# Four norms of a 1024-wide layer pair: VectorE sums the squared chunks while their projection still runs, and the matrix of ones on TensorE takes two or three chunks in place of eight

## The chip, the cores and the metric

The kernel runs on one core of one Trainium2 chip. The metric is the device time of one execution in microseconds (us); lower is better. Beside it stands one profiled execution, whose span runs from its first to its last instruction.

## The reference

Two transformer layers in a row, on one sequence of S = 256 tokens with D = 1024 features, all in float32. Cut to what matters here:

```python
def rms_norm(x, gain):
    y = x * lax.rsqrt(jnp.mean(x * x, axis=-1, keepdims=True) + 1e-6)
    return y * gain

# first layer
mix = concat([rms_norm(o_sb, g_grp_sb), rms_norm(o_mla, g_grp_mla)]) @ w_o
x = x + rms_norm(mix, g_post_mix)                        # norm "postmix"
u = causal_depthwise_conv(rms_norm(x, g_pre_ffn) @ w_up) # norm "preffn"
f = (gelu(gate) * val) @ w_down
x = x + rms_norm(f, g_post_ffn)                          # norm "postffn"
e = p @ w_ple
g = sigmoid(rms_norm(x, g_ple_gate) @ w_ple_gate + b)    # norm "plegate"
x = x + rms_norm(g * e, g_post_ple)                      # norm "postple"
# second layer
xn = rms_norm_2(x, norm_mix)                             # norm "mix2"
...
h = x + merged @ w_out
hn = rms_norm_2(h, norm_ffn)                             # norm "ffn2"
return h + (silu(hn @ w_gate) * (hn @ w_up)) @ w_down
```

Each norm needs, for every token, the sum of 1024 squares.

## The kernel before, in words

Activations lie transposed: features on the 128 partitions, tokens along a row. A 1024-wide activation is eight chunks of 128x256 numbers. The sum of squares of a token therefore runs over partitions and over the eight chunks. ScalarE squares each chunk into `SQ[:, c, :]` and raises `sq_ready`; `stat(name, chunks)` on TensorE (line 640) multiplies each of the eight chunks with a 128x128 matrix of ones in float32 and accumulates them in one PSUM tile, so every partition gets the sum. Every such product is two MATMUL records in the profile, so eight chunks are x16. Then `root` on ScalarE (line 1033) takes the square root into RTT, and `inverse_root` on VectorE (line 1502) the reciprocal into RS or RSF. `residual` on VectorE (lines 1588 to 1595) scales, adds to X, and makes the low halves HA of the next operand (line 1522) in between.

The weights are a stream of tiles of eight 128x128 blocks. Each weight and each activation is split into a high and a low half, and a block is three matmuls (lines 578, 579 and 580) of 128x256. A weight tile is prepared in two steps, up to six tiles ahead of its use: `weights` on ScalarE rounds raw to whi (line 1014), and then VectorE (line 1494) or GpSimd (line 561), a fixed one of the two for each tile, computes wlo = raw - whi. `ahead(o)` on ScalarE and VectorE stands behind the work for output o and prepares what may be prepared once o is finished. Of the tiles behind the projections here VectorE has those that follow `("wo", 1)`, `4`, `6`, `7`; `("down", 2)`, `6`; `("gate", 2)`, `5`; `("wout", 1)`, `3`, `4`, `6`, `7`. GpSimd has the others.

Every engine executes its list in the order in which the program writes it, and a wait on a semaphore holds everything behind it on that engine. The order around the four norms:

- **postmix.** TensorE: `wo` 0 to 7, `stat("postmix")`, `memk` 0 to 3, `stat("preffn")`, `up`. VectorE: for each m, wait for product `("wo", m)` and `ahead`; then `inverse_root`, `residual`. ScalarE for each m: square (line 1026), copy to Y (line 1058), `ahead`.
- **postffn.** TensorE: `down` 0 to 7, `ple` 0 and 1, `stat("postffn")`, `ple` 2 to 7, `stat("plegate")`, `gate`. VectorE and ScalarE over `down` as over `wo`; ScalarE takes the outputs of `down` in pairs, since two share a bank.
- **postple.** TensorE: `gate` 0 to 7, `stat("postple")`, five eighths of `memv`, `stat("mix2")`, the rest of `memv`, `kv2`. VectorE for m of 0 to 8: scale the product of `gate` m into Y (line 1834), `ahead`, then the product of chunk m - 1 with the embedding (line 1839), which ScalarE squares. `memv` starts when `root` has read the bank of `stat("postple")`.
- **ffn2.** TensorE: `wout` 0 to 7, `stat("ffn2")`, `up2`. VectorE for each m: add the product to X (line 2089), `ahead`, and the low half of chunk m - 1 (line 1522); ScalarE: square and high half of chunk m, `ahead`.

The lines of `stat` that the change touches, and the end of the ffn2 loop on VectorE:

```python
for i in range(len(chunks)):
    pe.wait_ge(sq_ready, SQ0[name] + i + 1)
    last = nc.tensor.matmul(dst[:, 0:w], mat[:, :], chunks[i][:, 0:w], start=i == 0, stop=...)
...
for m in range(8):                       # VectorE, ffn2
    wait_product(dve, o)
    nc.vector.tensor_tensor(X[:, m, :], product(o)[:, 0:S], X[:, m, :], ALU.add)
    ahead(o)
    if m:
        x_low("hf", "norm_ffn_2", (m - 1,))
wait_freed(dve, ("wout", 7))
x_low("hf", "norm_ffn_2", (7,))
```

Of the kernel before, what the change touches and what calls it, by code (L numbers as in the profile page):

```python
# [12 lines left out]
ALU = mybir.AluOpType  # L13
# [4 lines left out]
S = 256  # L18
# [236 lines left out]
def bases(pairs):  # L255

    out, c = {}, 0
    for name, n in pairs:
        out[name] = c
        c += n  # L260
    return out
# [5 lines left out]
         ("preffn", 8), ("memk0", 1), ("memk1", 1), ("postffn", 8), ("plegate", 8), ("postple", 8), ("mix2", 8), ("ks", 2), ("kw", 2),  # L267
         ("q0", 2), ("q1", 2), ("qm0", 2), ("qm1", 2), ("kc", 1), ("lnvar", 4), ("ffn2", 8)]
SQ0 = bases(NORMS)
RT_ORDER = ["h1", "qlat", "kvlat", "mem", "osb", "omla", "postmix", "preffn", "memk0", "memk1", "postffn", "plegate",  # L270
            "postple", "mix2", "ks", "kw", "q0", "q1", "qm0", "qm1", "kc", "lnvar", "ffn2"]
RT = {n: i for i, n in enumerate(RT_ORDER)}
TN0 = bases([("h1", 4), ("ql", 1), ("kvl", 1), ("mem", 4), ("xn2", 4)])
# [7 lines left out]
def program(nc, stream, xT, memT, pT, pos, consts, w2, out):  # L281
    ctx = ExitStack()
    with ctx:
        def sb(name, shape, dt=F32):
            return ctx.enter_context(nc.sbuf_tensor(name, shape, dt))

        def sem(name):
            return ctx.enter_context(nc.semaphore(name))
# [8 lines left out]
        SQ = sb("SQ", [P, DC, S])  # L297
# [87 lines left out]
        sq_ready = sem("sq_ready")  # L385
# [48 lines left out]
        schain = sem("schain")  # L434
        pchain = sem("pchain")
        stored = sem("stored")

        def split_wait(eng, n):

            eng.wait_ge(lo_vector if lo_on_vector(n) else lo_pool, LO_COUNT[n])  # L440

        def product(o):
            k = BANK[o]
            if k < NBANK:
                return PROD[:, k, :]
            if k == NBANK:
                return OP[:, :]
            at = (k - 4) % 2 * 512 + o[1] % 2 * S
            return (SC if k < 6 else TP)[:, at:at + S]

        def wait_product(eng, o):
            last = last_block(o)
            if last is not None and last % BPT == BPT - 1:
                eng.wait_ge(w_used, last // BPT + 1)
            else:
                eng.wait_ge(y_done, Y_COUNT[o])

        def free(o):
            return y_free[BANK[o]]

        def wait_freed(eng, o):

            if o in FREE_COUNT:
                eng.wait_ge(y_free[BANK[o]], FREE_COUNT[o])
            else:
                eng.wait_ge(rt_ready, RT[o[1]] + 1)
# [8 lines left out]
        def end_tile(o):  # L475

            last = last_block(o)
            return -1 if last is None else (last + 1) // BPT - 1
# [86 lines left out]
        def _(pe):  # L565
            def begin(o):
                if PREV[o] is not None:
                    wait_freed(pe, PREV[o])
                return product(o)
# [60 lines left out]
            def stat(name, chunks, mat=ones, wide=False):  # L630

                dst = begin(("stat", name))
                if wide:
                    pe.wait_ge(sq_ready, SQ0[name] + dict(NORMS)[name])
                    nc.tensor.matmul(dst, mat[:, :], chunks, start=True, stop=True).then_inc(y_done, 1)
                    return
                for i in range(len(chunks)):
                    pe.wait_ge(sq_ready, SQ0[name] + i + 1)
                    w = 2 * CMP if name == "kc" else S
                    last = nc.tensor.matmul(dst[:, 0:w], mat[:, :], chunks[i][:, 0:w], start=i == 0,  # L640
                                            stop=i == len(chunks) - 1)
                last.then_inc(y_done, 1)
# [255 lines left out]
            for name, kv in (("cmpk", 0), ("cmpv", 1)):  # L898

                dst = begin((name, 1))[0:2 * CMP, 0:S]  # L900
                pe.wait_ge(a_lo, SP0["bk"] + kv + 1)
                for c in range(16):
                    n, i = divmod(POS[FIRST[name] + 2 * c], BPT)
# [573 lines left out]
        def _(dve):  # L1477
            done = {"lo": 0, "links": 0}

            def link(ins):  # L1480

                done["links"] += 1
                ins.then_inc(vchain, 1)
                dve.wait_ge(vchain, done["links"])

            def weights(upto):

                while done["lo"] < min(upto, NTILES):
                    n = done["lo"]
                    done["lo"] += 1  # L1490
                    if not lo_on_vector(n):
                        continue
                    dve.wait_ge(hi_done, n + 1)
                    nc.vector.tensor_tensor(wlo[:, n % NSPLIT, :], raw[:, n % NRAW, :],  # L1494
                                            whi[:, n % NSPLIT, :].bitcast(F32), ALU.subtract).then_inc(lo_vector, 1)

            def ahead(o):
                weights(end_tile(o) + 1 + NSPLIT)

            def inverse_root(name, width=S, dst=RS):  # L1500
                dve.wait_ge(rt_ready, RT[name] + 1)
                nc.vector.reciprocal(dst[:, 0:width], RTT[:, RT[name] % 2, 0:width]).then_inc(rs_ready, 1)  # L1502
                dve.wait_ge(rs_ready, RT[name] + 1)

            def rs2():
                return RS[:, 0:S].unsqueeze(1).to_broadcast((P, 2, S))

# [11 lines left out]
            def low(H, name, c, src, gain=1.0, base=0):  # L1519

                dve.wait_ge(a_hi, SP0[name] + c + 1)
                nc.vector.scalar_tensor_tensor(out=H[:, base + c, S:2 * S], in0=src, scalar=gain,  # L1522
                                               in1=H[:, base + c, 0:S].bitcast(F32), op0=ALU.mult,
                                               op1=ALU.subtract).then_inc(a_lo, 1)
# [58 lines left out]
            def residual(name, gain=None, split=None):  # L1583


                for c in range(0, 8, 2):
                    if gain is None:
                        link(nc.vector.tensor_tensor(SQ[:, c:c + 2, :], Y[:, c:c + 2, :], rs2(), ALU.mult))
                    else:
                        for k in range(c, c + 2):  # L1590
                            ins = nc.vector.scalar_tensor_tensor(
                                out=SQ[:, k, :], in0=Y[:, k, :], scalar=CV[:, COL[gain] + k:COL[gain] + k + 1],
                                in1=RS[:, 0:S], op0=ALU.mult, op1=ALU.mult)
                        link(ins)
                    nc.vector.tensor_tensor(X[:, c:c + 2, :], X[:, c:c + 2, :], SQ[:, c:c + 2, :],
                                            ALU.add).then_inc(x_ready, 1)
                    if split and c:
                        x_low(*split, (c - 2, c - 1))
                if split:
                    x_low(*split, (6, 7))  # L1600

            def x_low(name, gain, chunks):
                for k in chunks:
                    low(HA, name, k, X[:, k, :], CV[:, COL[gain] + k:COL[gain] + k + 1])
# [147 lines left out]
            for m in range(8):  # L1752
                wait_product(dve, ("wo", m))
                ahead(("wo", m))
            inverse_root("postmix")
            residual("postmix", split=("ffn", "g_pre_ffn"))
            for m in range(4):
# [40 lines left out]
            for j in range(FC):  # L1798
# [16 lines left out]
                if j in MEMK_AT:  # L1815
                    i = MEMK_AT[j]
# [4 lines left out]
            for m in range(8):  # L1821
                wait_product(dve, ("down", m))
                ahead(("down", m))
            ahead(("ple", 1))
            inverse_root("postffn")
            residual("postffn", split=("ph", "g_ple_gate"))
# [3 lines left out]
            for m in range(9):  # L1830
                if m < 8:
                    o = ("gate", m)
                    wait_product(dve, o)
                    nc.vector.tensor_tensor(Y[:, m, :], product(o)[:, 0:S], RSF[:, :], ALU.mult).then_inc(
                        free(o), 1)
                    ahead(o)
                if m:
                    dve.wait_ge(gate_tanh, m)
                    nc.vector.scalar_tensor_tensor(out=Y[:, m - 1, :], in0=G1[:, (m - 1) % 2, 0, :], scalar=1.0,
                                                   in1=EE[:, m - 1, :], op0=ALU.add, op1=ALU.mult).then_inc(  # L1840
                        ge_ready, 1)
            inverse_root("postple")
            residual("postple", "g_post_ple")

# [241 lines left out]
            for m in range(8):  # L2086
                o = ("wout", m)
                wait_product(dve, o)
                nc.vector.tensor_tensor(X[:, m, :], product(o)[:, 0:S], X[:, m, :], ALU.add).then_inc(free(o), 1)
                ahead(o)  # L2090
                if m:
                    x_low("hf", "norm_ffn_2", (m - 1,))
            wait_freed(dve, ("wout", 7))
            x_low("hf", "norm_ffn_2", (7,))

            wait_freed(dve, ("gate", 7))
# [161 lines left out]
```

## Time and profile before

| | us |
|---|---|
| three runs | 962.84, 969.40, 970.59 |
| median of the runs | 969.40 |
| the profiled execution, device time | 968.41 |
| its span, first to last instruction | 966.7 |
| outside the span (968.41 - 966.7) | 1.7 |

Durations below come from the profiled execution, which lies 1.0 us under the median of the runs. Its mean granted TensorE clock is 0.952 of full speed. TensorE (PE) is busy for 93% of the span, VectorE (DVE) for 71%, ScalarE (ACT) for 53%, GpSimd (POOL) for 33%. In the trace PEld is TensorE's loading of weights, and SPq the queue that issues the DMAs.

### The profile page before, as it was taken

Reading aid. Unit: us, or ns where it says so; the run is one execution under the profiler, and the core shown is the slowest. Engines: PE = TensorE matmul, PEld = TensorE weight load, DVE = VectorE, ACT = ScalarE, POOL = GpSimd, SP = SyncE. Lnnn points to the kernel's source line nnn. Section 1 sums busy time; section 2 is a strip of 40 time slices with the busy share of each in tenths; the row PEclk is TensorE's granted clock in tenths of the full one; section 3 lists DMA queues with packets and bytes.
Section 4 is the critical chain, followed back from the end, with each engine's and each line's share of the span. In section 5 each row is a group of like instructions: output and inputs, shape, how many; then the busy total and the mean of one; then the engine's idle time right before and its main releaser. Section 6 shows DMA issues by size and latency. Waiting matters only on the chain.

```text
span 966.7 us, 16928 instructions
## 1 busy us (share of the span) xinstructions
PE 897.8 (93%) x6718; PEld 855.5 (88%) x6718; DVE 683.5 (71%) x986; ACT 511.3 (53%) x926; POOL 318.4 (33%) x150
## 2 busy tenths in 40 slices
PE   3997779999999998899999899999997999999998
PEld 3995669999999998787988789888996999999998
DVE  7857752899889994757889878844677476666573
ACT  5467445654565566765755654446344544444441
POOL 3644103122333323262655732222343223223220
PEclk8999789999999998999999999988898999999999
DMA  5834004354565654350755532221354456656641
GB/s 188 282 111 153 22 1 115 105 185 140 169 215 171 202 182 152 103 178 29 237 173 158 204 100 85 69 66 66 109 154 131 135 159 195 187 176 183 189 153 44
DMA packets 54078, 137.18 MB, mean 142 GB/s; under 512 B 6000, under 2 KB 24816, under 8 KB 53872
## 3 DMA queue, kind: packets, MB, share of 16 engines
q1 hardware_dynamic: 54000, 136.11, 44.5%
q8 instruction: 53, 0.87, 0.4%
q14 instruction: 25, 0.20, 0.1%
HBM read 135.03 MB, written 1.05 MB: 141 GB/s over the span
## 4 chain that ended last, share of the span: by engine, by line
PE 75%; DVE 16%; ACT 5%; issue 4%; DMA 0%; DVEq 0%; SPq 0%; ACTq 0%
PE PROD L578 14%; PE PROD L579 14%; PE PROD L580 14%; PE OP L763 3%; PE SC L719 3%; DVE wlo L1494 3%; DVE RS L1502 2%; PE PROD L640 2%; PE OP L578 2%; PE OP L580 2%; PE OP L579 2%; PE SC L578 2%; PE SC L579 2%; PE SC L580 2%; PE TP L580 2%
## 5 line engine op out<-in xcount | busy, mean ns | idle before, releaser
L561 POOL TENSOR_TENSOR wlo<-raw,whi 128x1024 fp32r<-128x1024 f32 x124 | 314.6, 2543 | 624.6 <-ACT whi L1014 624.5
L578 PE MATMUL PROD<-HA,whi 128*128 128x256 f32 x1096 | 320.4, 292 | 15.7 <-DVE HA L1522 8.8
L579 PE MATMUL PROD<-HA,wlo 128*128 128x256 f32 x1096 | 315.6, 288 | 0.0
L580 PE MATMUL PROD<-HA,whi 128*128 128x256 f32 x1096 | 315.3, 288 | 0.0
L1014 ACT ACTIVATE whi<-raw 128x1024 fp32r<-128x1024 f32 x252 | 261.6, 1050 | 46.5 <-PE PROD L580 22.6
L1494 DVE TENSOR_TENSOR wlo<-raw,whi 128x1024 fp32r<-128x1024 f32 x128 | 186.8, 1463 | 96.2 <-ACT whi L1014 96.0
L578 PEld LDWEIGHTS PROD<-HA,whi 128*128 128x128 f32 x1096 | 216.6, 198 | 18.8 <-DVE HA L1522 9.4
L579 PEld LDWEIGHTS PROD<-HA,wlo 128*128 128x128 f32 x1096 | 216.4, 197 | 0.6 <-issue 0.5
L580 PEld LDWEIGHTS PROD<-HA,whi 128*128 128x128 f32 x1096 | 215.9, 197 | 0.0
L1776 DVE SCALAR_TENSOR_TENSOR YC<-Y,CV,YC 128x255 f32<-128x255 f32 x88 | 66.9, 762 | 2.2 <-ACT YC L1208 0.7
L1502 DVE RECIPROCAL RS<-RTT 128x256 f32<-128x256 f32 (+2 forms) x18 | 42.8, 2379 | 20.7 <-ACT RTT L1033 20.7
L578 PE MATMUL SC<-ACTS,whi 128*128 128x256 f32 x176 | 51.3, 292 | 4.8 <-DVE ACTS L1522 3.8
L640 PE MATMUL PROD<-SQ,ones 128*128 128x256 f32 (+1 forms) x160 | 41.4, 408 | 13.4 <-ACT SQ L1026 13.4
L578 PE MATMUL OP<-HA,whi 128*128 128x256 f32 x184 | 53.0, 288 | 0.2 <-DVE HA L1522 0.2
L579 PE MATMUL OP<-HA,wlo 128*128 128x256 f32 x184 | 52.1, 283 | 0.0
L580 PE MATMUL OP<-HA,whi 128*128 128x256 f32 x184 | 52.1, 283 | 0.0
L579 PE MATMUL SC<-ACTS,wlo 128*128 128x256 f32 x176 | 51.0, 290 | 0.0
L580 PE MATMUL SC<-ACTS,whi 128*128 128x256 f32 x176 | 50.9, 289 | 0.0
L578 PE MATMUL PROD<-HB,whi 128*128 128x256 f32 x160 | 47.0, 294 | 3.8 <-DVE HB L1522 3.7
L578 PE MATMUL TP<-ACTS,whi 128*128 128x256 f32 x176 | 49.8, 283 | 0.0
L579 PE MATMUL TP<-ACTS,wlo 128*128 128x256 f32 x176 | 49.8, 283 | 0.0
L580 PE MATMUL TP<-ACTS,whi 128*128 128x256 f32 x176 | 49.8, 283 | 0.0
(319 smaller groups left out, 1724.0 us busy)
## 6 DMA issues: line engine op xcount, KB each, us to landing
raw<-stream SPq DMA_DIRECT2D x208, 512.0 KB, 3.8
raw<-stream SPq DMA_DIRECT2D x136, 128.0 KB, 2.4
raw<-stream SPq DMA_DIRECT2D x8, 384.0 KB, 3.1
raw<-stream SPq DMA_DIRECT2D x8, 256.0 KB, 3.1
X<-xT SPq DMA_DIRECT2D x2, 512.0 KB, 4.7
E<-memT SPq DMA_DIRECT2D x1, 1024.0 KB, 5.9
out<-X SPq DMA_DIRECT2D x8, 128.0 KB, 2.0
PX<-pT SPq DMA_DIRECT2D x1, 256.0 KB, 3.9
```

What stands on the lines that cost most here:

```text
L561: nc.gpsimd.tensor_tensor(wlo[:, n % NSPLIT, :], raw[:, n % NRAW, :], whi[:, n % NSPLIT, :].bitcast(F32), ALU.subtract).then_inc(lo_pool, 1)
L578: nc.tensor.matmul(dst, wh, hi, start=start, stop=False, skip_group_check=True)
L579: nc.tensor.matmul(dst, wl, hi, start=False, stop=False, skip_group_check=True)
L580: last = nc.tensor.matmul(dst, wh, lo, start=False, stop=stop, skip_group_check=True)
L640: last = nc.tensor.matmul(dst[:, 0:w], mat[:, :], chunks[i][:, 0:w], start=i == 0, stop=i == len(chunks) - 1)
L719: last = nc.tensor.matmul(SC[:, at:at + kw], a, b, start=True, stop=kind == "mem", skip_group_check=True)
L763: last = nc.tensor.matmul(OP[:, j * dv:(j + 1) * dv], PT[0:w, i * P:(i + 1) * P], v, start=kb == 0, stop=kb == nkb - 1, skip_group_check=True)
L1014: nc.scalar.activation(whi[:, n % NSPLIT, :], raw[:, n % NRAW, :], ACT.Copy).then_inc(hi_done, 1)
L1494: nc.vector.tensor_tensor(wlo[:, n % NSPLIT, :], raw[:, n % NRAW, :], whi[:, n % NSPLIT, :].bitcast(F32), ALU.subtract).then_inc(lo_vector, 1)
L1502: nc.vector.reciprocal(dst[:, 0:width], RTT[:, RT[name] % 2, 0:width]).then_inc(rs_ready, 1)
L1776: ins = nc.vector.scalar_tensor_tensor(out=y[:, shift:S], in0=src[:, 0:S - shift], scalar=CV[:, at:at + 1], in1=y[:, shift:S], op0=ALU.mul ...
```

## The change

A new semaphore `sq_summed`, and on VectorE a function `sum_squares(name, c)` that adds squared chunks into chunk 0 of SQ. For postmix, postple and ffn2 chunks 0 to 6 are summed, for postffn chunks 0 to 5. TensorE then waits for `sq_summed` and multiplies chunk 0 (the sum) and the chunks that are left: two products for the three norms, three for postffn. The sums per norm are two adds of two chunks (128x512 numbers), one add of 128x256, and, where seven chunks are summed, one more of 128x256. The calls are written into VectorE's list behind the `ahead` of the named outputs. `link` makes VectorE wait for the instruction just issued.

```diff
+SUMMED = {"postmix": 7, "postffn": 6, "postple": 7, "ffn2": 7}
...
+        sq_summed = sem("sq_summed")
...
-                for i in range(len(chunks)):
+                summed = SUMMED.get(name, 0)
+                if summed:
+                    pe.wait_ge(sq_summed, list(SUMMED).index(name) + 1)
+                    nc.tensor.matmul(dst[:, 0:S], mat[:, :], chunks[0], start=True, stop=False)
+                for i in range(summed, len(chunks)):
                     pe.wait_ge(sq_ready, SQ0[name] + i + 1)
...
+            def sum_squares(name, c):
+
+                if c == 7 and SUMMED[name] < 7:
+                    return
+                dve.wait_ge(sq_ready, SQ0[name] + c)
+                if c == 7:
+                    nc.vector.tensor_tensor(SQ[:, 0, :], SQ[:, 0, :], SQ[:, 6, :], ALU.add).then_inc(sq_summed, 1)
+                    return
+                link(nc.vector.tensor_tensor(SQ[:, 0:2, :], SQ[:, 0:2, :], SQ[:, c - 2:c, :], ALU.add))
+                if c == 6:
+                    ins = nc.vector.tensor_tensor(SQ[:, 0, :], SQ[:, 0, :], SQ[:, 1, :], ALU.add)
+                    if SUMMED[name] == 6:
+                        ins.then_inc(sq_summed, 1)
+                    else:
+                        link(ins)
...
             for m in range(8):
                 wait_product(dve, ("wo", m))
                 ahead(("wo", m))
+                if m in (4, 6, 7):
+                    sum_squares("postmix", m)
...
                 wait_product(dve, ("down", m))
                 ahead(("down", m))
+                if m in (5, 7):
+                    sum_squares("postffn", m - 1)
...
                                                    in1=EE[:, m - 1, :], op0=ALU.add, op1=ALU.mult).then_inc(
                         ge_ready, 1)
+                if m in (5, 7, 8):
+                    sum_squares("postple", m - 1)
...
                 ahead(o)
                 if m:
                     x_low("hf", "norm_ffn_2", (m - 1,))
+                if m in (4, 6):
+                    sum_squares("ffn2", m)
             wait_freed(dve, ("wout", 7))
+            sum_squares("ffn2", 7)
             x_low("hf", "norm_ffn_2", (7,))
```

## Rows read from the trace of the kernel before

**Rows 1.** The page: busy time, chain by engine, the matmuls with ones

```profile
PE 897.8 (93%) x6718; PEld 855.5 (88%) x6718; DVE 683.5 (71%) x986; ACT 511.3 (53%) x926; POOL 318.4 (33%) x150
...
PE 75%; DVE 16%; ACT 5%; issue 4%; DMA 0%; DVEq 0%; SPq 0%; ACTq 0%
...
L640 PE MATMUL PROD<-SQ,ones 128*128 128x256 f32 (+1 forms) x160 | 41.4, 408 | 13.4 <-ACT SQ L1026 13.4
```

**Rows 2.** The chain in order of time: start, us, what

```profile
169.10 3.46 PE PROD L640 x16
...
389.07 3.47 PE PROD L640 x16
...
434.23 0.70 PE PROD L640 x2
```

**Rows 3.** Stretches: length; busy PE, PEld, DVE, ACT, POOL; clock; DMA share; GB/s

```profile
172.50:184.00 11.50, 11.50 (x98) 11.50 (x97) 10.73 (x14) 8.68 (x19) 2.41 (x1) 1.00 0.32 104
...
776.00:966.00 190.00, 187.41 (x1562) 187.21 (x1561) 116.66 (x159) 76.43 (x104) 48.51 (x20) 1.00 0.52 161
```

**Rows 4.** Timeline of VectorE at postmix: start, us, instruction, idle before it

```profile
168.08 1.22 DVE L1494 TENSOR_TENSOR wlo<-raw,whi 128x1024 fp32r<-128x1024 f32 x1 [4.53 <-ACT whi L1014]
170.93 1.22 DVE L1494 TENSOR_TENSOR wlo<-raw,whi 128x1024 fp32r<-128x1024 f32 x1 [1.63 <-ACT whi L1014]
...
174.88 0.69 DVE L1588 TENSOR_TENSOR SQ<-Y,RS 128x512 f32<-128x512 f32 x1
```

**Rows 5.** Timeline of VectorE and GpSimd at postffn

```profile
389.49 1.22 DVE L1494 TENSOR_TENSOR wlo<-raw,whi 128x1024 fp32r<-128x1024 f32 x1 [7.41 <-ACT whi L1014]
...
395.65 2.75 DVE L1595 TENSOR_TENSOR X<-X,SQ 128x512 f32<-128x512 f32 x1
...
391.02 2.37 POOL L561 TENSOR_TENSOR wlo<-raw,whi 128x1024 fp32r<-128x1024 f32 x1 [2.86 <-ACT whi L1014]
395.40 2.45 POOL L561 TENSOR_TENSOR wlo<-raw,whi 128x1024 fp32r<-128x1024 f32 x1 [2.01 <-ACT whi L1014]
```

**Rows 6.** Timeline at postple: VectorE, GpSimd, ScalarE, TensorE

```profile
429.29 4.44 DVE L1839 SCALAR_TENSOR_TENSOR Y<-G,EE 128x256 f32<-128x256 f32 x2
...
428.60 4.84 POOL L561 TENSOR_TENSOR wlo<-raw,whi 128x1024 fp32r<-128x1024 f32 x2 [3.68 <-ACT whi L1014]
...
433.76 0.42 ACT L1026 ACTIVATE SQ<-Y 128x256 f32<-128x256 f32 x1 [0.55 <-DVE Y L1839]
...
435.54 0.47 PE L621 MATMUL PROD<-whi,HB 128*128 128x512 f32 x1 [0.61 <-issue]
```

**Rows 7.** Timeline at ffn2: TensorE, then VectorE

```profile
768.61 3.19 PE L640 MATMUL PROD<-SQ,ones 128*128 128x256 f32 x14
...
772.56 0.47 PE L578 MATMUL OP<-HA,whi 128*128 128x256 f32 x1
...
775.67 0.32 PE L578 MATMUL OP<-HA,whi 128*128 128x256 f32 x1
...
765.22 0.42 DVE L2089 TENSOR_TENSOR X<-PROD,X 128x256 f32<-128x256 f32 x1
...
769.12 1.85 DVE L1494 TENSOR_TENSOR wlo<-raw,whi 128x1024 fp32r<-128x1024 f32 x1 [2.76 <-ACT whi L1014]
...
771.29 0.41 DVE L2089 TENSOR_TENSOR X<-PROD,X 128x256 f32<-128x256 f32 x1
773.54 1.23 DVE L1494 TENSOR_TENSOR wlo<-raw,whi 128x1024 fp32r<-128x1024 f32 x1 [1.83 <-ACT whi L1014]
774.68 0.87 DVE L1522 SCALAR_TENSOR_TENSOR HA<-X,CV,HA 128x256 fp32r<-128x256 f32 x2
```

**Rows 8.** Stretches around pauses of TensorE, columns as in Rows 3

```profile
365.60:369.40 3.80, 0.04 (x1) 0.04 (x1) 3.09 (x6) 1.65 (x4) 0.00 (x0) 0.86 0.52 178
369.40:375.10 5.70, 5.70 (x27) 5.70 (x28) 2.54 (x3) 4.24 (x9) 2.47 (x1) 0.50 0.45 132
375.10:387.00 11.90, 11.90 (x101) 11.90 (x101) 1.23 (x1) 7.14 (x14) 6.04 (x3) 1.00 0.46 146
```

## The prediction

> **What bounds the kernel now.** I read the page first: TensorE is busy for 93% of the span and carries 75% of the chain that ended last, and the products with ones are 41.4 us of its busy time [rows 1]. They overlap, so busy time is not their price. The chain in order of time gives that: eight chunks at postmix take 3.46 us on the path and at postffn 3.47 us, that is 0.433 us a chunk; at postple only the last chunk is on the path, 0.70 us [rows 2]. Then the stretches behind the norms. From 172.5 to 184 and from 776 to 966 TensorE is 100% and 99% busy at full clock, with no more than half of the time of the DMA engines in use [rows 3]; a delay at the start of such a stretch has nothing to be made up from and goes through to the end. Last, the timeline of VectorE around each norm, because the new semaphore ties TensorE to that engine's list. There the question is not how much VectorE has to do (it sits idle for 4.53 and 1.63 us at postmix [rows 4]) but what stands in its list ahead of the last sum. That is `ahead` of the last output, and where VectorE owns the tile it is an instruction that waits for ScalarE.
>
> **postmix.** Before, the eight chunks start at 169.10, as the last projection ends, and end at 172.56 [rows 2]. After, VectorE makes sums 4 and 6 in time (behind the row at 168.08, ending 169.30: one add of 512 numbers at 0.69, the price of the row at 174.88, and one of 256 at about 0.4, to 170.4). But sum 7 stands behind the wlo of `ahead(("wo", 7))`, which waits for ScalarE's whi and runs from 170.93 to 172.15 [rows 4]. The sum is done at 172.5 and TensorE's two products at 172.5 + 0.87 = 173.4. The norm comes 0.9 us later, not 2.6 earlier, and TensorE has paused for 3.4 us where it had no pause. VectorE's residual chain moves by the same 0.9; TensorE goes on with `memk`, whose 11.5 us are packed [rows 3].
>
> **postffn.** Sum 6 stands behind the wlo at 389.49, which ends at 390.71 [rows 5]: its first add then ends at 391.4. Now GpSimd comes in. Its wlo of the next tile is due at 391.02 and takes 2.37 us. The row for X at 395.65 has 2.75 us where the same form takes 0.69: GpSimd runs from 395.40 to 397.85, and the add ends at 398.40, behind it [rows 5]. So VectorE's second add, which starts after GpSimd is due, should wait until 391.4 + 2.4 = 393.8 and end at 394.1. Three products: 394.1 + 1.3 = 395.4 against 389.07 + 3.47 = 392.54, 2.9 us later. If the add did not wait it would be 391.8 + 1.3 = 393.1, 0.6 later; those are the bounds. I take 2.9, since the row of X is the same form beside the same operation. Here the norm leads straight into the residual chain, which is the path until the next norm [rows 2, 5].
>
> The Trainium skill says of this, in "SBUF — State Buffer", section "SBUF: two separate sides", that the port pair shared by VectorE and GpSimd "is an exclusive lock, not a bandwidth split", also for a VectorE operation with two SBUF inputs. By that rule every one of the 15 new adds can be held for a whole GpSimd instruction; by the rule the term is 2.9, without it 0.6. The row of X agrees with it.
>
> **postple.** Three adds (0.69, 0.4 and 0.4 us) come onto VectorE between the product of chunk 6 and TensorE's last wait. The two products at 429.29 already take 4.44 us beside GpSimd's two instructions from 428.60 to 433.44 [rows 6]. Sum 4 pushes Y of chunk 6, and with it ScalarE and GpSimd, by about 0.6; sum 6 then waits for GpSimd's second instruction, to about 434.1, and behind it come its two adds, the product of chunk 7 and sum 7: done at about 435.7, with two products 436.6, against 434.23 + 0.70 = 434.93 [rows 2, 6]. I take 2.0 later with the slower products of a half clock (0.70 against 0.43 a chunk [rows 2]); bounds 1.0 (VectorE slips its adds in ahead of GpSimd) and 3.0 (one more GpSimd instruction). The six chunks saved ran before while TensorE waited anyway: no gain. `memv` starts 0.6 behind the norm as before [rows 6].
>
> **ffn2.** This is the large term. VectorE and ScalarE already set the pace here: each instruction of the one waits for the other [rows 7]. Sum 4 (0.7) comes ahead of the add at 765.22 and pushes all behind it; sum 6 (1.1) comes between the wlo that ends at 770.97 and the add at 771.29. That add is at 773.1 then. The squares, high half and whi of ScalarE and the wlo at 773.54 follow it, so the wlo ends at 776.5; behind it the low half of chunk 6 (0.4), sum 7 (0.4), and TensorE starts its two products at 777.3. `up2` starts at 778.2. Before, eight chunks were squeezed in from 768.61, `up2` began at 772.56, waited a little for the low halves and had its last block at 775.67; after, the last of its eight blocks (0.36 each) starts at 778.2 + 2.5 = 780.7 [rows 7]. 5.0 us later, and all of it passes on [rows 3]. Lower bound: sums 4 and 6 fall wholly into VectorE's waits of 2.76 and 1.83 us; then sum 7 still stands behind the wlo that ends at 774.77, `up2` starts at 776.3, and the term is 3.2.
>
> **The clock.** TensorE gets pauses of about 3.4 (postmix), 5 (postffn), 7 (postple, partly there before) and 8.6 us (ffn2). The trace has a pause of 3.8 us from 365.6, after it the granted clock is 0.50 (1.2 GHz) until 375.1; 27 matmuls take 5.70 us where 101 take 11.90 at 1.00 (2.4 GHz) [rows 8], so 27 x (0.211 - 0.118) = 2.5 us are lost. None of the four norms shows how it would be after its own pause. Bounds 0 and 2.5 us each; I take 2.0 for postmix and ffn2, whose work behind is packed, 0.6 for postffn (only its three products are on the path), and 0.6 more for `memv` at postple.
>
> The Trainium skill, "TensorE: Matmul & The Clock Gate", Part 1, calls the throttled rate the default, which activity lifts. By it no pause of this kind is free; the pause at 365.6 agrees.
>
> **Sum.** postmix 0.9 + 2.0, postffn 2.9 + 0.6, postple 2.0 + 0.6, ffn2 5.0 + 2.0: 16.0 us later. On the profiled execution that is 968.4 + 16.0 = 984.4, 985.4 beside the median. A little may be given back where VectorE sets the pace in the first feed-forward layer, so I say 984.5.
>
> **The rivals.**
> 1. *The saving is real.* TensorE drops 6 + 5 + 6 + 6 = 23 chunks x 0.433 = 10.0 us, and the time is 959.4. This holds where the last sum is raised less than 2.6 us (2.2 for postffn) behind the last projection. The idle VectorE speaks for it; the place behind `ahead` speaks against it, with 3.4, 5, 7 and 8.6 us read from the rows. Chance 0.04.
> 2. *Order alone, no clock loss.* The pauses leave the clock at 1.00: 0.9 + 2.9 + 2.0 + 5.0 = 10.8, about 979.5. For it: where in a pause the clock falls may depend on the run. Against it: rows 8. Chance 0.2.
> 3. *The adds find cover.* All lower bounds, with 2 us of clock: 0.9 + 0.6 + 1.0 + 3.2 + 2.0 = 7.7, about 976.5. For it: VectorE's idle times [rows 4, 5, 7]. Chance 0.18.
> 4. *More half clock and more GpSimd.* Both upper bounds: 0.9 + 2.9 + 3.0 + 5.0 + 4 x 2.5 = 21.8, about 991. Chance 0.08.
> My forecast, 981 to 989, has 0.5.
>
> **Range and chances.** 975 to 991 leaves out the first rival, the lower half of the third and the end of the fourth. A measurement of this kernel can tell about 1% (9.7 us) from no change. Over 979.1 lie the forecast, the fourth and most of the second rival: slower 0.76. Within 1%: most of the third and some of the second, 0.2. Faster 0.04.
>
> **What the profile after would show.** Line of the ones: 160 - 46 = 114 records. At each of the four norms TensorE idle before its first product with ones, released by VectorE's add, for about 3.4, 5, 7 and 8.6 us; clock 0.50 behind the first and the last; at postffn an add of 256 numbers of over 2 us beside a wlo of GpSimd. The forecast is wrong if the sum comes before the wlo of `ahead`, if ScalarE's whi comes much earlier than in these rows, or if the stretch after 776 has slack that I don't see.

## The result and the profile after

| | before | after |
|---|---|---|
| median of four runs each, us | 968.84 | 988.01 |
| lowest to highest, us | 962.84 to 970.59 | 985.83 to 994.47 |
| profiled execution, us | 968.41 | 987.14 |
| its span, us | 966.7 | 985.4 |
| mean granted TensorE clock | 0.952 | 0.943 |

The ratio is 1.022, with a 95% interval of 1.0155 to 1.0286, and the medians lie 19.2 us apart (the means, which the ratio follows, 21.3), where the sum of the prediction has 16.0. The predicted 984.5 us lies 3.5 under the median.

In the trace after, `stat` has two lines: L642 is the product of the sum, L646 that of the chunks that are left. L1519, L1521 and L1517 are VectorE's adds (the pair of chunks, the two halves of the pair, chunk 6). First the page: TensorE has 46 instructions fewer, 23 chunks of two records [rows 1], and is busy for 2.9 us less in a span that is 18.7 us longer.

```profile
span 985.4 us, 16857 instructions
...
PE 894.9 (91%) x6672; PEld 851.6 (86%) x6672; DVE 692.0 (70%) x1001; ACT 511.5 (52%) x926; POOL 318.6 (32%) x150
```

Where TensorE waits, from postmix to the end (engine and line, for whom, total us, times, longest):

```profile
PE PROD L642 <- DVE SQ L1517: 19.3, 3, 8.8
PE PROD L642 <- DVE SQ L1521: 4.9, 1, 4.9
PE PROD L646 <- ACT SQ L1032: 4.7, 4, 1.8
```

The first two rows are new: 24.2 us in four pauses, each ended by VectorE's last add. The third is what is left of TensorE's waiting for squares.

**ffn2**, the largest pause. Timeline of VectorE, then of TensorE, in the trace after:

```profile
781.93 1.83 DVE L1500 TENSOR_TENSOR wlo<-raw,whi 128x1024 fp32r<-128x1024 f32 x1 [2.76 <-ACT whi L1020]
783.68 0.47 DVE L1544 SCALAR_TENSOR_TENSOR HA<-X,CV,HA 128x256 fp32r<-128x256 f32 x1
784.07 0.68 DVE L1519 TENSOR_TENSOR SQ<-SQ 128x512 f32<-128x512 f32 x1
784.79 0.42 DVE L1521 TENSOR_TENSOR SQ<-SQ 128x256 f32<-128x256 f32 x1
785.25 0.42 DVE L2117 TENSOR_TENSOR X<-PROD,X 128x256 f32<-128x256 f32 x1
787.50 1.22 DVE L1500 TENSOR_TENSOR wlo<-raw,whi 128x1024 fp32r<-128x1024 f32 x1 [1.83 <-ACT whi L1020]
788.64 0.48 DVE L1544 SCALAR_TENSOR_TENSOR HA<-X,CV,HA 128x256 fp32r<-128x256 f32 x1
789.03 0.42 DVE L1517 TENSOR_TENSOR SQ<-SQ 128x256 f32<-128x256 f32 x1
...
789.60 1.19 PE L642 MATMUL PROD<-SQ,ones 128*128 128x256 f32 x2 [8.76 <-DVE SQ L1517]
```

The same wlo, low half and add to X stand here as in [rows 7], with the adds between them. VectorE still waits 2.76 and 1.83 us for ScalarE's whi: the adds did not fall into those waits but ahead of what the waits depend on, and the add to X stands 1.9 us later against the matmuls ahead of the norm than in [rows 7]. The last sum comes behind the wlo of `ahead(("wout", 7))`.

**postffn.** VectorE, then GpSimd, then TensorE, after:

```profile
400.46 1.23 DVE L1500 TENSOR_TENSOR wlo<-raw,whi 128x1024 fp32r<-128x1024 f32 x1 [4.16 <-ACT whi L1020]
401.60 0.69 DVE L1519 TENSOR_TENSOR SQ<-SQ 128x512 f32<-128x512 f32 x1
402.32 2.44 DVE L1521 TENSOR_TENSOR SQ<-SQ 128x256 f32<-128x256 f32 x1
...
401.99 2.50 POOL L563 TENSOR_TENSOR wlo<-raw,whi 128x1024 fp32r<-128x1024 f32 x1 [2.86 <-ACT whi L1020]
...
404.92 1.19 PE L642 MATMUL PROD<-SQ,ones 128*128 128x256 f32 x2 [4.88 <-DVE SQ L1521]
405.90 1.91 PE L646 MATMUL PROD<-SQ,ones 128*128 128x256 f32 x4
```

An add of 256 numbers that takes 0.42 at ffn2 takes 2.44 here, and ends 0.27 us behind GpSimd's wlo. Three products take 2.9 us where eight took 3.47 [rows 2]: they run at half clock.

**postple and postmix.** The same at postple (two adds held, GpSimd, TensorE's 6.97 us, part of which it waited before too), and the chain of waits through postmix, where whi, wlo and the last add stand in a row, with TensorE's pause of 3.57 us behind them:

```profile
445.62 2.84 DVE L1519 TENSOR_TENSOR SQ<-SQ 128x512 f32<-128x512 f32 x1
448.49 2.44 DVE L1521 TENSOR_TENSOR SQ<-SQ 128x256 f32<-128x256 f32 x1
...
445.34 5.32 POOL L563 TENSOR_TENSOR wlo<-raw,whi 128x1024 fp32r<-128x1024 f32 x2 [4.41 <-ACT whi L1020]
...
451.88 1.19 PE L642 MATMUL PROD<-SQ,ones 128*128 128x256 f32 x2 [6.97 <-DVE SQ L1517]
...
177.59 0.95 ACT whi L1020
...
178.67 1.23 DVE wlo L1500
179.90 0.35 DVE SQ L1517
...
180.38 0.67 PE L642 MATMUL PROD<-SQ,ones 128*128 128x256 f32 x2 [3.57 <-DVE SQ L1517]
```

The stretches behind postmix and ffn2 (columns as in Rows 3): TensorE is packed, the clock at 0.81 and 0.87, so part of each stretch is at 1.2 GHz; before, both were at 1.00 [rows 3]. The last row says that a delay at ffn2 meets no slack until the end.

```profile
181.10:190.00 8.90, 8.90 (x62) 8.87 (x61) 6.48 (x7) 4.45 (x10) 2.40 (x1) 0.81 0.16 58
...
791.00:797.00 6.00, 6.00 (x45) 5.90 (x44) 2.60 (x3) 3.33 (x5) 0.04 (x1) 0.87 0.12 48
797.00:981.00 184.00, 184.00 (x1535) 184.00 (x1535) 112.92 (x154) 75.39 (x102) 48.29 (x20) 1.00 0.52 162
```

**How the difference is measured.** Apart from the products with ones, both traces have the same 6558 matmuls in the same order. For each, start after minus start before is its shift, and the *step* of a norm is its shift behind the norm less that ahead of it. That takes out whatever happened elsewhere. The shift is 7.7 us already ahead of postmix, the first changed place; it grows by 0.5 in the first feed-forward layer, falls by 6.9 between postple and ffn2, and the four steps make 17.4. Together 18.7, the difference of the spans. Of the 0.5, 0.4 belongs to the change: the other two versions with a late postmix have it at the same place (0.36 us each), the others 0.02 at most, those with an early postmix aside. The 7.7 and the -6.9 are the attention stages, where nothing was changed and TensorE's clock was down for different lengths of time; that they nearly cancel in these two traces is chance (TensorE's busy us and clock, before and after, the stretch ahead of postmix, then the one ahead of ffn2):

```profile
85.00:168.00 83.00, 64.48 (x443) 0.84 0.17 51
```

```profile
85.00:176.00 91.00, 74.90 (x445) 0.72 0.14 46
```

```profile
470.00:750.00 280.00, 262.94 (x1866) 0.92 0.38 123
```

```profile
490.00:760.00 270.00, 250.12 (x1845) 0.97 0.38 126
```

### The profile page after: what moved, and what is told of

The parts are those of the page before. It is cut to its first block, busy times and chain, and to the rows that moved or that the text cites. A ratio compares the mean times of both kernels' runs of the same rounds, so it can differ in the third digit from the quotient of the medians.

```text
span 985.4 us, 16857 instructions
## 1 busy us (share of the span) xinstructions
PE 894.9 (91%) x6672; PEld 851.6 (86%) x6672; DVE 692.0 (70%) x1001; ACT 511.5 (52%) x926; POOL 318.6 (32%) x150
## 4 chain that ended last, share of the span: by engine, by line
PE 74%; DVE 15%; ACT 5%; issue 4%; DMA 1%; SPq 0%; DVEq 0%; ACTq 0%
PE PROD L580 14%; PE PROD L582 14%; PE PROD L581 14%; PE SC L725 3%; PE OP L769 3%; DVE wlo L1500 3%; PE OP L580 2%; PE OP L581 2%; PE OP L582 2%; DVE RS L1508 2%; PE SC L580 2%; PE SC L582 2%; PE SC L581 2%; ACT whi L1020 2%; PE TP L582 2%
## 5 line engine op out<-in xcount | busy, mean ns | idle before, releaser
L580 PEld LDWEIGHTS PROD<-HA,whi 128*128 128x128 f32 x1096 | 214.0, 195 | 18.2 <-DVE HA L1544 7.5
L581 PEld LDWEIGHTS PROD<-HA,wlo 128*128 128x128 f32 x1096 | 214.0, 195 | 0.6 <-issue 0.5
L582 PEld LDWEIGHTS PROD<-HA,whi 128*128 128x128 f32 x1096 | 213.7, 195 | 0.0
L581 PE MATMUL PROD<-HB,wlo 128*128 128x256 f32 x160 | 46.6, 291 | 0.0
```

Of the source, the lines that this page charges most:

```text
L580: nc.tensor.matmul(dst, wh, hi, start=start, stop=False, skip_group_check=True)
L581: nc.tensor.matmul(dst, wl, hi, start=False, stop=False, skip_group_check=True)
L582: last = nc.tensor.matmul(dst, wh, lo, start=False, stop=stop, skip_group_check=True)
```

## The experiments

Each version has one trace, and all steps below are against the one trace of the kernel before. At an unchanged postmix, postffn or ffn2 the step is 0.0 in every trace; a changed one came out 0.0 to 0.3 us differently in a second version with the same change. The versions were timed beside 13 to 17 runs of the kernel before, which spread over 14 to 22 us (961.3 to 980.5, 962.0 to 976.1, 963.1 to 984.6). Six of the ten versions were timed once; such a time says little, and what follows rests on the steps and, where there is one, the interval.

**Each norm alone.** Only that norm stays in SUMMED, the calls of the others are removed, for example:

```diff
-SUMMED = {"postmix": 7, "postffn": 6, "postple": 7, "ffn2": 7}
+SUMMED = {"ffn2": 7}
...
-                if m in (4, 6, 7):
-                    sum_squares("postmix", m)
```

> The change at postmix alone. Theory A: the norm ends 0.8 to 1.4 us later against the last projection and TensorE's work behind it runs at half clock for a while: step of 2.3 to 3.1, as in the full change (2.7). Rival (the delay depends on where the chip's clock falls in the pause, and may stay out): a step of about 1.

> The change at postffn alone. Measure: the start of the same projection matmul in this trace and in that of the kernel before, its shift just behind the norm less its shift just ahead of it. Theory A (the last sum stands behind the wlo of ahead and behind GpSimd's instruction, and TensorE comes back at half clock): the step is 4 to 5.5 us as in the full change, and none at the other three norms. Rival B (the four norms feed each other, a delayed one shifting the next into collisions): a step well under 4 us alone.

> The change at postple alone. Theory A (VectorE's adds wait for GpSimd's two wlo instructions): the norm ends 1.6 to 2.2 us later against the last gate matmul, and the step behind the norm is 2 to 3 us, depending on how long memv runs at half clock, which it does in the kernel before too. Rival B (the adds fit beside the wait that is there anyway): a step under 1 us.

> The change at ffn2 alone. Theory A (order of VectorE's list, plus half clock behind the pause): a step of 6 to 7.5 us at ffn2, of which about 5 is order; no step elsewhere; time some 7 us over the kernel before. Rival B (the four delays are not independent): a step under 5 us or a total that differs from the step by over 3 us beyond the noise of the attention stages.

Measured steps at the own norm: 2.7, 4.7, 3.7 and 6.8 us. At each of the other three norms the unchanged order gave 0.0, except at postple, of which below. The full change had 2.7, 5.0, 3.0 and 6.7. So the costs of postmix, postffn and ffn2 are independent and add up to within 0.3 us; postple allows no such test. Timed, ffn2 alone gave 1.0026 of the kernel before (0.9981 to 1.0072): the interval just reaches the 0.7% that the step says and holds no change as well, so the timing alone would have settled nothing.

**postffn without the second add.**

```diff
-                link(nc.vector.tensor_tensor(SQ[:, 0:2, :], SQ[:, 0:2, :], SQ[:, c - 2:c, :], ALU.add))
-                if c == 6:
-                    ins = nc.vector.tensor_tensor(SQ[:, 0, :], SQ[:, 0, :], SQ[:, 1, :], ALU.add)
-                    ...
+                ins = nc.vector.tensor_tensor(SQ[:, 0:2, :], SQ[:, 0:2, :], SQ[:, c - 2:c, :], ALU.add)
+                if c == 6:
+                    ins.then_inc(sq_summed, 1)
...
+                    nc.tensor.matmul(dst[:, 0:S], mat[:, :], chunks[1], start=False, stop=False)
```

> postffn alone, without the second add of sum 6 (128x256); TensorE takes four products (chunks 0, 1, 6, 7) in place of three. Theory A (exclusive port pair: only the second add is held by GpSimd's wlo): the semaphore comes about 2.4 + 0.3 us earlier, one product more costs 0.4, so the step at postffn falls by about 2.3 us, to 2 to 3. Rival B (the add costs its own 0.4 us and nothing is held): the step is the same as with two adds within 0.3 us.

Measured: step 2.1 us, 2.6 less than with both adds. One add of 0.42 us less and one product more took off 2.6; the chain of waits has only the first add, and TensorE right behind it:

```profile
399.16 0.70 DVE SQ L1520
399.86 0.14 issue
400.00 0.67 PE PROD L642 x2
```

In this trace GpSimd's wlo starts at 399.55, while the first add runs, as in the full change. The second add was held by GpSimd, as the prediction priced it.

**ffn2 with the sums ahead of `ahead`.**

```diff
                 nc.vector.tensor_tensor(X[:, m, :], product(o)[:, 0:S], X[:, m, :], ALU.add).then_inc(free(o), 1)
+                if m in (4, 6, 7):
+                    sum_squares("ffn2", m)
                 ahead(o)
                 if m:
                     x_low("hf", "norm_ffn_2", (m - 1,))
-                if m in (4, 6):
-                    sum_squares("ffn2", m)
             wait_freed(dve, ("wout", 7))
-            sum_squares("ffn2", 7)
```

> ffn2 alone, the same adds at m = 4, 6 and 7, but ahead of the ahead call, where VectorE waits for ScalarE's whi anyway. Theory A1 (place in the list, and the clock): the sum is done at about the time at which the last square is, TensorE's norm ends where it did before within 0.5 us, but TensorE still pauses about 3.4 us where it used to run seven products, comes back at half clock, and loses 1 to 2.5 us: step +1 to +3. Theory A2 (place in the list only): step within 0.6 us of nothing. Rival B (the adds cost the same wherever they stand): step 5 us or more.

Measured: step 1.5 us in place of 6.8, with the same adds, the same products and the same semaphore. Timeline of VectorE and TensorE, and the stretch behind the norm:

```profile
763.57 1.77 DVE L1500 TENSOR_TENSOR wlo<-raw,whi 128x1024 fp32r<-128x1024 f32 x1 [1.77 <-ACT whi L1020]
...
765.99 0.41 DVE L1517 TENSOR_TENSOR SQ<-SQ 128x256 f32<-128x256 f32 x1
767.90 1.23 DVE L1500 TENSOR_TENSOR wlo<-raw,whi 128x1024 fp32r<-128x1024 f32 x1 [1.50 <-ACT whi L1020]
...
766.55 0.67 PE L642 MATMUL PROD<-SQ,ones 128*128 128x256 f32 x2 [3.49 <-DVE SQ L1517]
...
767.30:771.30 4.00, 4.00 (x22) 3.97 (x21) 3.40 (x4) 2.41 (x4) 0.00 (x0) 0.58 0.65 211
```

The last sum now comes ahead of the wlo of `ahead(("wout", 7))`. TensorE still paused for 3.49 us: what holds the sum is the part of VectorE's list that leads to the add of m = 7, with the wlo at 763.57, and the last square stands behind that add as well. The norm ends 0.4 us later than before, and the clock behind it is 0.58 for 4 us.

**The same, with the pause filled.**

```diff
                 if summed:
+                    for _ in range(14):
+                        nc.tensor.matmul(dst[:, 0:P], mat[:, :], mat[:, :], start=True, stop=True)
                     pe.wait_ge(sq_summed, list(SUMMED).index(name) + 1)
```

> ffn2 alone with the adds ahead of the ahead call, as in the run that had a step of +1.5, and 14 unused products of the matrix of ones with itself ahead of the wait for the sum. Theory A1 (those 1.5 us are the half clock behind the pause): granted clock 1.00 behind the norm and a step of 0 within 0.3 us. Rival (they are the handover and the last products): the step stays at 1.2 to 1.8.

Measured: step 0.1 us, and the clock behind the norm 1.00. Fourteen idle products (x28, 3.29 us) leave a pause of 0.27:

```profile
773.26 3.29 PE L642 MATMUL PROD<-ones 128*128 128x128 f32 x28
776.82 0.70 PE L644 MATMUL PROD<-SQ,ones 128*128 128x256 f32 x2 [0.27 <-DVE SQ L1519]
...
777.00:787.00 10.00, 10.00 (x80) 9.84 (x81) 7.55 (x9) 5.50 (x8) 2.42 (x1) 1.00 0.40 125
```

So at ffn2 the place of the three sums in the list costs 5.3 us (6.8 to 1.5) and the clock behind even the short pause 1.4 (1.5 to 0.1). The edit moved the sums 4, 6 and 7 together; how much each is worth is not shown.

**The full change with all four pauses filled** (the same loop with 12, 19, 26 and 34 products).

> The full change, and ahead of each wait for the sum TensorE runs products of the matrix of ones with itself (128x128, two records each, about 0.22 us) into the norm's own bank, which the first real product overwrites: 12 at postmix, 19 at postffn, 26 at postple, 34 at ffn2, so that most of each pause is filled. Their results are not used. Theory A (part of the cost is the half clock behind the pauses): the order part stays and the clock part goes; steps of about 0.9 at postmix (2.7 in the full change), 3 to 3.5 at postffn (5.0), 1 to 2.5 at postple (3.0), 5.0 at ffn2 (6.7), together 10 to 12 in place of 17.4. Rival (the pause itself costs nothing beyond its length): steps as in the full change.

| step, us | predicted (order + clock) | full change | norm alone | full, filled |
|---|---|---|---|---|
| postmix | 0.9 + 2.0 | 2.7 | 2.7 | 1.2 |
| postffn | 2.9 + 0.6 | 5.0 | 4.7 | 2.8 |
| postple | 2.0 + 0.6 | 3.0 | 3.7 | 0.4 |
| ffn2 | 5.0 + 2.0 | 6.7 | 6.8 | 5.2 |
| sum | 10.8 + 5.2 | 17.4 | 18.0 | 9.6 |

```profile
PE PROD L644 <- DVE SQ L1519: 3.0, 3, 1.1
...
447.00:460.00 13.00, 12.84 (x58) 10.46 (x56) 9.62 (x17) 6.35 (x14) 2.39 (x1) 1.00 0.00 1
```

Three of the pauses are down to 3.0 us together, and the clock is 1.00 in the 10 us behind postmix and ffn2 and, as the last line shows, behind postple. The steps are 7.8 us smaller than in the full change. 5.2 of that lie at postmix, postffn and ffn2 (1.6, 2.2 and 1.4 before rounding); of the 2.6 at postple 1.6 may have come without filler, as shown below. The expectation had 1 to 2.5 at postple, 3 to 3.5 at postffn and 10 to 12 in all: 0.4, 2.8 and 9.6 lie under it. The time is 1.0127 of the kernel before (1.0066 to 1.0189) where the full change has 1.022 (1.0155 to 1.0286); the intervals overlap, so that the times point the same way and no more.

**A version in which the sums have cover: postmix and postffn, early.**

```diff
+SUMMED = {"postmix": 7, "postffn": 6}
...
                 wait_product(dve, ("wo", m))
+                if m == 4:
+                    sum_squares("postmix", 4)
+                if m == 6:
+                    sum_squares("postmix", 6)
+                    sum_squares("postmix", 7)
                 ahead(("wo", m))
...
                 ahead(("down", m))
+                if m == 5:
+                    sum_squares("postffn", 4)
+                    sum_squares("postffn", 6)
```

> Only postmix and postffn summed, with the sums moved ahead of the ahead calls: at postmix sums 6 and 7 behind product 6 and ahead of its wlo, at postffn sums 4 and 6 behind product 5. postple and ffn2 as in the kernel before. Theory A (place in the list decides, and with no pause the clock stays): TensorE has no pause, the norms take 2 and 3 products in place of 8: steps of -2.0 to -2.6 at postmix and -1.5 to -2.2 at postffn, 0 elsewhere, the time about 4 us (0.4%) under the kernel before. Rival B (each handover from VectorE or each add costs TensorE time wherever it stands): steps of 0 or more.

Measured: -2.3 at postmix, -1.1 at postffn, less than the 1.5 to 2.2 expected, ratio 0.9966 (0.9928 to 1.0005), which still holds no change. The two products at postmix follow the last projection with no pause. But 0.7 us of the 2.3 is given back at the next norm, `preffn`, in this version and in the next: its last two chunks now wait for their squares and take 0.70 us each in the chain. At postffn the adds of 512 numbers take 2.54 us together (x2) and the last one 2.50, beside GpSimd, and are still in time:

```profile
167.69 0.67 PE L642 MATMUL PROD<-SQ,ones 128*128 128x256 f32 x2
168.20 0.60 PE L646 MATMUL PROD<-SQ,ones 128*128 128x256 f32 x2
...
379.61 2.54 DVE L1519 TENSOR_TENSOR SQ<-SQ 128x512 f32<-128x512 f32 x2 [1.43 <-PE TP L582]
382.19 2.50 DVE L1521 TENSOR_TENSOR SQ<-SQ 128x256 f32<-128x256 f32 x1
...
385.00 0.60 PE L642 MATMUL PROD<-SQ,ones 128*128 128x256 f32 x2
...
387.44 0.51 ACT L1039 ACTIVATE RTT<-PROD,eps 128x256 f32<-128x256 f32 x1
```

The products at postffn are done near 386.5, but ScalarE takes the root at 387.44, behind a whi and two copies: half of the saving went into the next list.

**The same with that order mended and two pauses filled.** ScalarE's `root("postffn")` ahead of the two copies of `ple`; 12 idle products ahead of the eight of postple; 15 idle products in the pause at the end of the first feed-forward layer [rows 8]:

```diff
+                        if up == "up" and m == 0 and c == FC - 1:
+                            dst = begin(("ple", 0))
+                            for _ in range(15):
+                                nc.tensor.matmul(dst[:, 0:P], ones[:, :], ones[:, :], start=True, stop=True)
                         if m == 0:
                             pe.wait_ge(a_lo, need_a + c + 1)
```

> The version with postmix and postffn summed early, and three edits that follow from the runs so far: at postffn ScalarE takes the root ahead of the two copies of ple 0 and 1; 12 unused products of ones with ones (128x128) ahead of the eight chunks of postple; 15 of them in TensorE's pause at the end of the first feed-forward layer, ahead of the last chunk of down 0. Theory A (half clock behind a pause costs, filler keeps it away): steps of about -2.3 at postmix, -1.1 to -1.7 at postffn, -2.0 to -2.6 at the pause in the feed-forward layer, and -1.6 at postple (granted clock 1.00 there); together 7 to 8 us under the kernel before (ratio 0.992 to 0.993). Rival (filler only takes time): the last two steps are 0 or above, 3.5 us under the kernel before.

Measured: 963.8 us beside 967.7, ratio 0.9926 (0.9881 to 0.9970; it follows the means), the only version here whose interval lies wholly under the kernel before; it overlaps that of the version without the three new edits. Steps: -2.3 postmix, -2.5 at the filled pause of the feed-forward layer (clock 1.00 where [rows 8] have 0.50), -1.0 postffn, -1.5 postple. The -2.5 is against a trace with a long stretch of half clock behind that pause: of the ten other traces, none of which has filler there, five lie within 0.2 us of the kernel before at this place and five are 1.0 to 1.3 us shorter, with a stretch of half clock half as long. The filler is thus worth 1.2 to 2.5 us, by the trace that it is compared with. Two of the three new edits are not shown to have done anything. The earlier root gave nothing at postffn: the reciprocal began 0.5 us earlier against the last projection, but VectorE's second X, at 391.94, waited for GpSimd (2.74 us) in place of the first, and the low halves behind it waited for ScalarE (394.93), which had the copies of `ple` and a whi, until 394.20, ahead of the squares and high halves. And at postple the version without filler had -1.6 as well.

```profile
366.00:376.00 10.00, 9.59 (x81) 9.39 (x81) 4.41 (x8) 6.98 (x14) 4.17 (x2) 1.00 0.50 157
...
391.94 2.74 DVE L1624 TENSOR_TENSOR X<-X,SQ 128x512 f32<-128x512 f32 x1
394.93 0.48 DVE L1551 SCALAR_TENSOR_TENSOR HA<-X,CV,HA 128x256 fp32r<-128x256 f32 x1 [0.25 <-ACT HA L1050]
...
391.40 2.73 POOL L563 TENSOR_TENSOR wlo<-raw,whi 128x1024 fp32r<-128x1024 f32 x1 [1.37 <-ACT whi L1027]
```

**What stays open at postple.** Where postple was left as before, its step was -0.3, -0.3, 1.2, 1.2, -1.6, -1.6 and -1.6 in seven traces. `memv` behind it runs at half clock for 3.4 us in the trace of before, not at all in the three traces with -1.6 and longer in the two with 1.2. The steps of 3.0 and 3.7 at this norm are thus known only to about 1.6 us either way, and so is the 0.4 with filler. The norm itself is known better. At the first matmul of `memv`, 0.61 us behind the norm and ahead of that half clock, the shift has grown by 3.0 us in the full change, 3.0 with postple alone and 2.0 with filler; where postple is unchanged it has grown by 0.0 in six of the seven traces and by 0.3 in one. So the norm came 2.0 us later by order, and 1.0 more because its own products ran at half clock (2.1 us, from 451.88 to 453.93, where the filled version has 1.1); what stays open is the clock of `memv`.

## Why the prediction was right, and where it was off

- *Sums behind `ahead`* (postmix 0.9, ffn2 5.0 of order). Right: with the clock part filled away 1.2 and 5.2 are left, and moving the same adds ahead of `ahead` took 5.3 us off at ffn2. Rival 3, by which the adds find cover in VectorE's waits, is out: at ffn2 the 2.76 and 1.83 us are still there beside the adds. Sum 4 and sum 6 pushed ScalarE's chain as forecast; the pauses were 3.57 and 8.76 us where 3.4 and 8.6 were read from the rows.
- *The second add behind GpSimd* (postffn, 2.9 of order). Right: 2.44 us for an add of 256 numbers, 2.8 us of step when filled, and 2.6 us less without that add. This is what "SBUF — State Buffer" of the Trainium skill, section "SBUF: two separate sides", states as an exclusive lock for a VectorE operation with two SBUF inputs; the traces agree: the second add, due while GpSimd's instruction of 401.99 ran, ended 0.27 us behind it. The other direction is only hinted at: that instruction started while VectorE's first add ran and took 2.50 us, where the one of 391.02 in [rows 5] took 2.37.
- *The clock term of postffn* was the step that failed in size: 0.6 was set, 2.2 was measured (5.0 less 2.8). The prediction put only the three products at half clock on the path, and priced even these too low: they alone cost 1.6 (2.9 us against 1.3). The first projections of `ple` behind them stand in the chain at half clock too, until 410.37, and the residual chain follows. With 5.0 against 3.5 this norm accounts for the whole 1.4 us by which the four steps together exceed the forecast of 16.0; the other three deviate by 0.4 us or less each.
- *The clock terms of postmix and ffn2*, 2.0 each, came out at 1.6 and 1.4; the mechanism is shown by the filler, which also rules out rival 2, order alone. The Trainium skill, "TensorE: Matmul & The Clock Gate", Part 1, has the throttled rate as the default that activity lifts; the fill agrees, 0.58 without it and 1.00 with it behind the same norm.
- *postple*, 2.0 + 0.6: the two held adds are there (2.84 and 2.44 us), and the 2.0 of order is what the filled version shows at the start of `memv`. The products of the norm at half clock cost 1.0 more, which the prediction took to be inside its 2.0; the 0.6 for `memv` has no measurement that is good enough.
- *No slack behind 776* and 46 records fewer: right.
- *The last line of the sum* failed: the prediction took 0.9 us off again (985.4 to 984.5) for something given back in the first feed-forward layer. Nothing was given back there; the shift grew by 0.5, of which 0.4 comes from the late postmix.
- The difference of the profiled executions is 1.4 us more than the four steps: that 0.5, and about 0.8 left of the attention stages. There luck helped, since 7.7 us of unchanged work lost to the clock ahead of postmix were met by 6.9 won behind postple. The mechanism is tested by the steps, not by how near 984.5 lies.
- Of the rivals, the saving of 10.0 us needed the last sum within 2.6 us of the last projection; it came after 3.57 and 8.76. The early version met that condition at postmix and got 2.3 of 2.6, and kept 1.6 behind `preffn`. Rival 4 took 2.5 us of clock at each norm, and 1.4 to 2.2 were measured at the three norms where it can be told.

## What to carry to other kernels

Work moved off the bottleneck engine onto an idle one can be free only if its last instruction stands ahead of whatever that engine's list makes it wait for: here the same adds cost 6.8 us or 1.5, by their place against the weight tiles that the list prepares. Price the pause that a new wait puts into TensorE twice, once for its length and once for the slower clock behind it, and if it can't be avoided fill it with idle products. Follow a saving past the next wait: of 2.3 us won at one norm, 0.7 was lost at the next. Short VectorE operations with two SBUF inputs should not be due while a long GpSimd instruction is; count each as one such instruction if they are.

## What the hardware showed that was not expected

- Idle products are worth real time: 15 of them in a pause of 3.8 us gave back 1.2 to 2.5 us, and 91 of them at the four norms at least 6.2 of the 7.8 us by which the steps fell.
- The same program, unchanged in the attention stages, differs there by 7 us from execution to execution, with TensorE's clock (0.84 and 0.72 in the stretch ahead of postmix). Ten runs of the version with ffn2 alone did not tell its 6.8 us from nothing, and two aligned traces show it to about 0.2. Aligned traces failed only where the half clock comes and goes anyway, behind postple and in the first feed-forward layer: there one trace of the kernel before is not enough.
